# Layer norm, router and first gather of a hybrid trunk, taken half by half and token tile by token tile

## The edit

It does several things in the stretch from the last taps to the first expert.

- Layer norm: channel tiles 4 to 7 get their taps in two pairs; the sum of squares is made by eight matmuls with `mean_w` over all the squares, which leave it on every partition; ScalarE takes the square root and VectorE the reciprocal over 128 x 256; centring and squares go in four pieces. The silu, its hi and its lo part go channel tile by channel tile. The repeated matmuls go from 12, 18, 6 and 20 to 0, 4, 0 and 16.
- Router: the second half of the product is done for token tile 0 first. The residual, the squares, the transposes, the logits (tokens on the partitions at once), the ranking and the pick of tile 0 stand beside the remaining products of tile 1. The 12 and 9 repeated matmuls in this part are gone.
- The gain of the norm moves from the tokens to the gathered columns; the row-wise normed tokens that later experts fetch are made after the first hidden product. The softmax moves behind the split of the fourth expert unit.

The diff, cut to its core ("..." also stands for longer removed runs, whose code is above):

```diff
-            pool.wait_ge(lnv_ready, 1)
-            nc.gpsimd.tensor_tensor(ln_rstd[:], ln_var[:], mhalf[:], ALU.pow).then_inc(lnr_ready, 1)
-            root_of_var(3)
...
+            for t in range(TT):
+                pool.wait_ge(tile_var, t + 1)
+                nc.gpsimd.tensor_tensor(rstd[:, t:t + 1], var[:, t:t + 1], mhalf[:, t:t + 1], ALU.pow).then_inc(tile_rstd, 1)
...
-            for g in range(2):
-                s = slice(4 * g, 4 * g + 4)
-                act.wait_ge(centred, g + 1)
+            act.wait_ge(consts, 6)
+            for h in range(KT // 2):
+                s = slice(2 * h, 2 * h + 2)
+                act.wait_ge(centred, h + 1)
                 nc.scalar.activation(sq[:, s, :], dw[:, s, :], ACT.Square).then_inc(sq_ready, 1)
+            act.wait_ge(var_t, 1)
+            nc.scalar.activation(ln_std[:, :], ps[:, 5, 0:SEQ], ACT.Sqrt, bias=ln_eps[:, 0:1]).then_inc(std_ready, 1)
             for k in range(KT):
                 act.wait_ge(ln_done, k // 2 + 1)
                 nc.scalar.activation(act_c[:, k, :], sq[:, k, :], ACT.Silu, scale=colv[:, k, V_LNG:V_LNG + 1],
                                      bias=colv[:, k, V_LNB:V_LNB + 1]).then_inc(silu_c, 1)
-                if k % 4 == 3:
...
+                act.wait_ge(silu_c, k + 1)
+                nc.scalar.activation(z_hi[:, k, :], act_c[:, k, :], ACT.Copy).then_inc(cz_hi, 1)
...
-            split_hi(U_MOE), split_hi(U_MOE + 1)
...
+            def piece_square(t, c):
+                s = slice(c * NC, (c + 1) * NC)
+                act.wait_ge(res_piece, TT * t + c + 1)
+                nc.scalar.activation(normed_f[:, t, s], res[:, t, s], ACT.Square, scale=D ** -0.5,
+                                     accum_out=ss[:, c, t:t + 1]).then_inc(squares, 1)
+            def routed_evac(b):
                 act.wait_ge(xr_t, b + 1)
-                nc.scalar.activation(routed_t[:, b, :], ps[:, 4 + b, :], ACT.Copy).then_inc(xr_out, 1)
...
+                nc.scalar.activation(routed_t[b], ps[:, 4 + b, :], ACT.Copy).then_inc(xr_out, 1)
+            def tokens_hi(t):
+                act.wait_ge(tile_rstd, t + 1)
+                for c in range(2):
+                    s = slice(c * NC, (c + 1) * NC)
+                    nc.scalar.activation(xs_hi[:, t, s], res[:, t, s], ACT.Copy, scale=rstd[:, t:t + 1]).then_inc(xs_hi_r, 1)
+            split_hi(U_MOE)
+            piece_square(0, 0), piece_square(0, 1)
+            routed_evac(0), routed_evac(1)
+            tokens_hi(0)
+            piece_square(1, 0)
+            split_hi(U_MOE + 1)
+            routed_evac(2)
+            piece_square(1, 1)
+            tokens_hi(1)
...
                 split_hi(first + 2)
-                tokens_in(0)
-                split_hi(first + 3), split_hi(first + 4)
+                for k in range(KT):
+                    act.wait_ge(gathered, k // 4 + 1)
+                    nc.scalar.activation(xe_hi[:, k, :], ps[:, 4 + k // 2, (k % 2) * P:(k % 2 + 1) * P], ACT.Copy,
+                                         scale=colv[:, k, V_FFN + 1:V_FFN + 2]).then_inc(xe0_hi_r, 1)
+                split_hi(first + 3)
+                act.wait_ge(lmax_r, TT)
+                for t in range(TT):
+                    nc.scalar.activation(gate[:, t, :], gate[:, t, :], ACT.Exp, scale=rstd[:, t:t + 1]).then_inc(exp_l, 1)
+                split_hi(first + 4)
...
+            head, pairs = range(4), ((4, 5), (6, 7))
...
-            taps(0, mine[8:])
...
+            taps(head, mine[8:])
+            join_taps(head)
+            for ks in pairs:
+                taps(ks, mine_1)
+                join_taps(ks)
...
             dve.wait_ge(mean_t, 1)
-            for g in range(2):
-                s = slice(4 * g, 4 * g + 4)
-                nc.vector.tensor_tensor(dw[:, s, :], dw[:, s, :], ps[:, 4:5, 0:SEQ].broadcast_to([P, 4, SEQ]),
+            for h in range(KT // 2):
+                s = slice(2 * h, 2 * h + 2)
+                nc.vector.tensor_tensor(dw[:, s, :], dw[:, s, :], ps[:, 4:5, 0:SEQ].broadcast_to([P, 2, SEQ]),
                                         ALU.subtract).then_inc(centred, 1)
-            for g in range(2):
...
+            dve.wait_ge(std_ready, 1)
+            link(nc.vector.reciprocal(ln_rstd[:, :], ln_std[:, :]))
+            def normalise(h):
+                s = slice(2 * h, 2 * h + 2)
+                nc.vector.tensor_tensor(sq[:, s, :], dw[:, s, :], ln_rstd[:, :].unsqueeze(1).broadcast_to([P, 2, SEQ]),
                                         ALU.mult).then_inc(ln_done, 1)
-            for g in range(2):
...
+            def rest_z(k):
+                dve.wait_ge(cz_hi, k + 1)
+                nc.vector.tensor_tensor(z_lo[:, k, :], act_c[:, k, :], z_hi[:, k, :].bitcast(F32), ALU.subtract).then_inc(cz_lo, 1)
+            normalise(0), normalise(1)
+            for k in range(KT):
+                rest_z(k)
+                if k in (1, 3):
+                    normalise(k // 2 + 2)
             split_lo(U_PW2 + 3)
             dve.wait_ge(bias_landed, 16)
             for t in range(TT):
                 ins = nc.vector.tensor_tensor(res[:, t, :], res[:, t, :], bias_row[:, :], ALU.add)
             link(ins)
             split_lo(U_MOE)
-            add_residual(U_MOE, 0, between=U_MOE + 1)
...
+            def add_piece(t, c):
+                if t == 0:
+                    dve.wait_ge(pw_done, c + 1)
+                else:
+                    dve.wait_ge(units_used, U_PW2 + 3 + c)
+                s = slice(c * NC, (c + 1) * NC)
+                nc.vector.tensor_tensor(res[:, t, s], res[:, t, s], ps[:, 2 * t + c, :], ALU.add).then_inc(res_piece, 1)
+            def tile_square(t):
+                dve.wait_ge(squares, 2 * TT * 3 + 2 * (t + 1))
+                nc.vector.scalar_tensor_tensor(out=var[:, t:t + 1], in0=ss[:, 0, t:t + 1], scalar=RMS_EPS, in1=ss[:, 1, t:t + 1],
+                                               op0=ALU.add, op1=ALU.add).then_inc(tile_var, 1)
+            def rest_tokens(t, c):
+                s = slice(c * NC, (c + 1) * NC)
+                dve.wait_ge(xs_hi_r, TT * t + c + 1)
+                nc.vector.scalar_tensor_tensor(out=xs_lo[:, t, s], in0=res[:, t, s], scalar=rstd[:, t:t + 1],
+                                               in1=xs_hi[:, t, s].bitcast(F32), op0=ALU.mult, op1=ALU.subtract).then_inc(xs_lo_r, 1)
+            def rank_tile(t):
+                dve.wait_ge(logits_t, t + 1)
+                link(nc.vector.tensor_copy(logit[:, t, :], ps[:, t, 0:NE]))
                 other = logit[:, t:t + 1, :].broadcast_to([P, NE, NE])
                 own = logit[:, t, :].unsqueeze(2).broadcast_to([P, NE, NE])
-                nc.vector.tensor_tensor(cmp_gt[:, t, :, :], other, own, ALU.is_gt)
...
+                nc.vector.tensor_tensor(beaten[:, t, :, 0:NE], other, own, ALU.is_gt)
+                link(nc.vector.tensor_tensor(beaten[:, t, :, NE:2 * NE], other, own, ALU.is_equal))
+                link(nc.vector.tensor_tensor(beaten[:, t, :, NE:2 * NE], beaten[:, t, :, NE:2 * NE], earlier[:, :, :], ALU.mult))
+                link(nc.vector.tensor_reduce(rank[:, t, :], beaten[:, t, :, :], AX.X, ALU.add))
+                nc.vector.tensor_scalar(chosen[:, t, :], rank[:, t, :], 1.5, None, ALU.is_lt).then_inc(ranked, 1)
+            def first_pick(t):
+                dve.wait_ge(counted, t + 1)
+                link(nc.vector.scalar_tensor_tensor(out=slot[:, t, 0:NE], in0=ps[:, t, 2 * NE:3 * NE], scalar=1.0,
+                                                    in1=chosen[:, t, :], op0=ALU.add, op1=ALU.mult))
+                nc.vector.tensor_scalar(pick[:, t, :], iota[:, 0:P], slot[:, t, 0:1], None, ALU.is_equal).then_inc(pick_r, 1)
+            def keep_logits(t):
+                link(nc.vector.tensor_reduce(small[:, t:t + 1], logit[:, t, :], AX.X, ALU.max))
+                nc.vector.tensor_scalar(gate[:, t, :], logit[:, t, :], small[:, t:t + 1], None, ALU.subtract).then_inc(lmax_r, 1)
+            add_piece(0, 0), add_piece(0, 1)
+            tile_square(0)
+            add_piece(1, 0)
+            dve.wait_ge(consts, 11)
+            rest_tokens(0, 0), rest_tokens(0, 1)
+            rank_tile(0)
+            add_piece(1, 1)
+            dve.wait_ge(ranked, 1)
+            first_pick(0)
+            dve.wait_ge(xr_t, 4)
+            nc.vector.tensor_copy(routed_t[3], ps[:, 7, :]).then_inc(xr_late, 1)
+            tile_square(1)
             link(nc.vector.memset(slot[:, :, NE:NE + 1], -1.0))
-            dve.wait_ge(counted, 1)
...
+            rank_tile(1)
+            rest_tokens(1, 0)
+            dve.wait_ge(ranked, 2)
+            first_pick(1)
+            rest_tokens(1, 1)
+            keep_logits(0), keep_logits(1)
...
-                make_pick(0, None)
-                dve.wait_ge(consts, 11)
+                def first_rest(k):
+                    dve.wait_ge(xe0_hi_r, (k | 1) + 1)
+                    nc.vector.scalar_tensor_tensor(
```

(176 more changed lines are left out.)

161 lines of the change are left out of this document (42 added, 119 removed).

## The computation

```python
# x: (1, 256, 1024) float32; two layers
h = x + recurrent_block(rms_norm(x), ...)          # RG-LRU
h = h + swiglu(rms_norm(h), ffn)                   # d_ff 3584
h = h + conformer_conv_module(rms_norm(h), ...)
h = h + moe_swiglu(rms_norm(h), router, ...)       # 8 experts, top 2, d_ff 3584 each
out = rms_norm(h)

def conformer_conv_module(h, w_pw1, b_pw1, dw_w, dw_b, ln_g, ln_b, w_pw2, b_pw2):
    val, gate = split(h @ w_pw1 + b_pw1)
    u = causal_depthwise_conv(val * sigmoid(gate), dw_w, dw_b)      # 31 taps
    mu = mean(u); var = mean((u - mu) ** 2)                         # over 1024 channels
    u = silu((u - mu) * rsqrt(var + 1e-5) * ln_g + ln_b)
    return u @ w_pw2 + b_pw2                                        # the "pointwise product"

def moe_swiglu(h, router, w_gate_up, w_down):
    logits = h @ router
    vals, idx = top_k(logits, 2); weights = softmax(vals)
    return sum(weight_e * swiglu_e(h) for the two experts chosen)
```

## The kernel as it stood

| stretch of the span, us | what runs | TensorE busy | VectorE busy | ScalarE busy | granted clock |
|---|---|---|---|---|---|
| 409.6 to 458.0 | depthwise taps | 48.40 | 47.28 | 44.07 | 1.00 |
| 458.0 to 480.0 | last taps, layer norm | 19.80 | 13.65 | 8.07 | 0.92 |
| 480.0 to 502.5 | pointwise product | 22.50 | 11.66 | 8.48 | 1.00 |
| 502.5 to 519.0 | RMS norm, router, ranking, gather | 15.52 | 13.42 | 9.46 | 1.00 |
| 519.0 to 535.0 | first expert, first units | 16.00 | 9.72 | 11.72 | 1.00 |
| 557.5 to 574.6 | one step of an expert | 17.10 | 14.76 | 12.42 | 1.00 |

### Its profile

One profiled execution on the slowest core, in us unless ns is written; L12 is line 12 of the kernel. 1 busy time (PEld: TensorE's weight loads), 2 busy tenths in 40 slices (PEclk: granted clock), 3 DMA queues, 4 the chain that ended last, 5 costly groups with the idle time before them and its releaser, 6 DMA issues.

```text
span 1513.0 us, 19458 instructions
## 1 busy us (share of the span) xinstructions
PE 1474.3 (97%) x6989; PEld 1214.5 (80%) x6989; DVE 1170.5 (77%) x940; ACT 980.7 (65%) x834; POOL 46.0 (3%) x46
## 2 busy tenths in 40 slices
PE   8989999999999999999999999999999999999995
PEld 7968888878987778888888888888888888888874
DVE  6775444445896688888888888888888888888895
ACT  5764343434593567777777777777777777777773
POOL 0100000000000100000000000000000000001100
PEclk9999999999999999999999999999999999999998
DMA  9545555554410499999999999999999999999992
GB/s 312 194 141 174 188 187 175 193 178 142 145 51 16 152 328 374 350 371 385 366 363 385 376 347 389 376 350 389 368 357 380 379 357 373 385 374 348 393 387 95
DMA packets 219382, 438.56 MB, mean 290 GB/s; under 512 B 7966, under 2 KB 10014, under 8 KB 219344
## 3 DMA queue, kind: packets, MB, share of 16 engines
q1 hardware_dynamic: 214912, 425.75, 78.4%
q0 software_dynamic: 2896, 10.49, 1.7%
q10 hardware_dynamic: 1536, 1.80, 0.4%
HBM read 432.24 MB, written 5.77 MB: 289 GB/s over the span
## 4 chain that ended last, share of the span: by engine, by line
PE 78%; issue 14%; DVE 3%; ACT 2%; POOL 1%; DMA 1%; DVEq 0%; POOLq 0%; SPq 0%; ACTq 0%
PE ps L1327 24%; PE ps L1329 24%; PE ps L1328 24%; PE ps L1498 3%; PE ps L1426 2%; PE ps L1380 1%; DVE w_lo L793 1%; ACT w_hi L430 1%; DMA y_rows<-normed_f 0%; DMA res<-in_x 0%; PE ps L1338 0%; PE ps L1601 0%; POOL xt_hi L406 0%; POOL xt_lo L406 0%; DVE sq_sum L1016 0%
## 5 line engine op out<-in xcount | busy, mean ns | idle before, releaser
L793 DVE TENSOR_TENSOR w_lo<-raw,w_hi 128x2048 fp32r<-128x2048 f32 x404 | 922.5, 2295 | 251.3 <-ACT w_hi L430 251.0
L430 ACT ACTIVATE w_hi<-raw 128x2048 fp32r<-128x2048 f32 x404 | 773.8, 1919 | 346.3 <-PE ps L1329 341.6
L1327 PE MATMUL ps<-w_lo,xe_hi 128*128 128x512 f32 x896 | 359.9, 402 | 1.5 <-DVE w_lo L793 1.5
L1328 PE MATMUL ps<-w_hi,xe_lo 128*128 128x512 f32 x896 | 353.3, 394 | 0.0
L1329 PE MATMUL ps<-w_hi,xe_hi 128*128 128x512 f32 x896 | 353.3, 394 | 0.0
L1327 PE MATMUL ps<-w_lo,ht_hi 128*128 128x512 f32 x560 | 221.3, 395 | 2.6 <-DVE ht_lo L1126 1.4
L1329 PE MATMUL ps<-w_hi,ht_hi 128*128 128x512 f32 x560 | 221.4, 395 | 0.0
L1328 PE MATMUL ps<-w_hi,ht_lo 128*128 128x512 f32 x560 | 221.0, 395 | 0.0
L1327 PEld LDWEIGHTS ps<-w_lo,xe_hi 128*128 128x128 f32 x896 | 168.9, 189 | 42.1 <-DVE w_lo L793 5.5
L1329 PEld LDWEIGHTS ps<-w_hi,xe_hi 128*128 128x128 f32 x896 | 168.7, 188 | 39.4
L1328 PEld LDWEIGHTS ps<-w_hi,xe_lo 128*128 128x128 f32 x896 | 169.0, 189 | 36.4
(11 more groups left out here) (230 smaller groups left out, 1196.0 us busy)
## 6 DMA issues: line engine op xcount, KB each, us to landing
raw<-in_moe_w_gate_up SPq DMA_DIRECT2D x224, 1024.0 KB, 7.6
raw<-in_moe_w_down SPq DMA_DIRECT2D x112, 1024.0 KB, 7.5
raw<-in_ffn_w_gate_up SPq DMA_DIRECT2D x28, 1024.0 KB, 5.0
raw<-in_ffn_w_down SPq DMA_DIRECT2D x14, 1024.0 KB, 4.9
raw<-in_cnv_w_pw SPq DMA_DIRECT2D x12, 1024.0 KB, 5.0
raw<-in_rec_w_in SPq DMA_DIRECT2D x8, 1024.0 KB, 11.9
raw<-in_rec_w_out SPq DMA_DIRECT2D x4, 1024.0 KB, 5.3
y_rows<-normed_f POOLq DMA_DIRECT2D x7, 512.0 KB, 6.9
```

Of the source, the lines that this page charges most:

```text
L430: nc.scalar.activation(w_hi[:, part, :], raw[:, slot_n, :], ACT.Copy).then_inc(hi_ready, 1)
L793: nc.vector.tensor_tensor(w_lo[:, part, :], raw[:, slot_n, :], w_hi[:, part, :].bitcast(F32), ALU.subtract).then_inc(lo_ready, 1)
L1327: nc.tensor.matmul(dst, sh, ml, start=start, stop=False, skip_group_check=loose)
L1328: nc.tensor.matmul(dst, sl, mh, start=False, stop=False, skip_group_check=loose)
```

## A guess before measuring

The prediction took a chain between engines, with TensorE-bound experts behind it, as the bound; 9 us (layer norm) + 6 (router) - 1 (first expert) = 14, from 1518.0 to 1504 us, range 1498 to 1511.

## Measured

The kernel needs nearly the same time, 0.27% less.

The changed kernel took 1513.87 us (median of 11 runs, 1513.04 to 1517.03) beside 1518.0 us for the kernel before (11 runs, 1516.06 to 1520.49). The ratio is 0.9973, 95% interval 0.9965 to 0.9981: faster by 4 us, where 14 were forecast. In a later comparison the same kernel took 1513.45 us against 1519.12 us, ratio 0.9968 (0.9958 to 0.9978).

A forecast was written before the change was run, and what follows sets the result against it.

The forecast's parts named there:

- What bounds the stretch: Last taps to first expert: a chain between engines, none at its limit; an earlier start ends the kernel earlier one for one.
- The rival: From the follow-ups: expert-unit loads set the pace, an earlier start gains nothing; 1517 to 1518 us with layer norm alone; no chance given.
- Layer norm, 9 us forecast: Taps to product start: without repeated matmuls and the VectorE reduction, the product starts near 471 instead of 480.1, 9 us gained.
- Routing by tiles, 6 us forecast: Product start to first expert: 33 us instead of 39 with tile 0 routed beside the last products, another 6 us gained.
- the clock as what could eat the gain: Layer norm and routing: falling clock, with VectorE late at tile 1's handovers, loses the 14 us and more, 1522 us; slower 0.05.
- First expert's opening, 1 us forecast: First expert's steps: softmax and 2.5 us of normed rows now on VectorE there cost about 1 us.

## Afterwards

### Why the forecast of 14 us became 4

**The main cause.** The new order puts work and a longer wait of TensorE into the opening of the first expert, and that opening takes back 7.0 of the 9.6 us that are won ahead of it. The change starts the first expert 9.6 us earlier, counted from the start of the tap matmuls in the two traces. The opening, from the expert's first product to its second step's transposes, took 38.2 us before and 45.1 us after. The largest single piece is two VectorE instructions, the normed rows, 2.4 us, which the change puts behind the first hidden product and ahead of two splits and the second expert's pick. TensorE waits 4.3 us for this pick instead of 1.9. In the trace after, the 7.0 us come apart so: 3.0 us up to the first hidden product (about 2.2 us of it eleven product matmuls at 0.43 us instead of 0.23 us, an estimate from these two lengths, the rest the exponential, see below), 2.4 us of rows up to the token search, and 1.6 us behind it, where about eight product matmuls ran at 0.43 us. So some 3.2 us are work put there by the change, and some 3.8 us are the low clock. The second large loss is in the routing, which gained 1.1 us and not 6.

The traces repeat this. The same way, from the first expert's first product to the second step's transposes, took 45.1, 45.1 and 45.2 us in the three traces with the rows at this place (the changed kernel twice, and once with 13 repeated matmuls in its routing). It took 41.4, 40.4 and 40.4 us in the three with the rows moved some steps later (alone, with 13 and with 21 repeated matmuls), and 39.7 us in the kernel before with the new layer norm alone, which has neither the rows nor the exponential there, but a fall of the clock behind the second pick.

The times show it less surely. With the two instructions alone moved, the kernel took 1509.9 us (ratio to before 0.9945, 0.9927 to 0.9964), in another comparison than the changed kernel's 1513.9 us (0.9973, 0.9965 to 0.9981) and 1513.5 us (0.9968, 0.9958 to 0.9978). With 21 repeated matmuls as well it took 1510.9 us beside 1513.5 us for the changed kernel. But with 13 repeated matmuls in the routing of both kernels, the one with the rows moved took 1512.0 us and the one without 1511.8 us, timed beside one another: no gain. Why is open; what a run loses ahead of the taps, which neither touches, differs by up to 3.4 us between the traces.

**What bounds the stretch: right for the way to the experts.** The forecast said that a chain between the engines bounds this way, and that an earlier start of the experts carries to the end one for one. The second half holds only behind the opening: from the second step's transposes to the end the two traces take 955.7 and 956.2 us. The rival, that the loads of the expert units set the pace, is out: with the layer norm of the change alone the kernel took 1512.8 us against 1519.7 beside it, where this rival would have left it near the time of before, and TensorE's waits in the first expert name VectorE.

**Layer norm, 9 us forecast: 8.5 us measured.** The product starts 62.0 us behind the start of the taps instead of 70.5. Inside it one price was missing: the reciprocal over 128 x 256 took 1.76 us. And the sixteen repeated matmuls did not set the start, as was thought, but the chain of square root (0.48), reciprocal (1.76), first scaling (0.70), silu, rounding and rest (0.61 + 0.42 + 0.44). Some 0.9 us of the 8.5 are the clock: before, it fell to 0.50 at 474 to 476 us and the twenty repeated matmuls ahead of the product took 5.53 us, where 0.23 us each would be 4.6; after, it stayed at 1.00 through the layer norm. This part alone is worth as much as the whole change: 1512.8 us with it alone (ratio 0.9958, 0.9941 to 0.9975).

**Routing by tiles, 6 us forecast: 1.1 us measured.** From product start to first expert it is 39.1 us before and 37.9 after. The forecast charged nothing for routing tile 0 beside the last products. But the product got longer: its last matmul ends 26.0 us behind the start of its first instead of 22.4, because the first channel tiles come one per 0.94 us from ScalarE and because tile 0's transposes (0.87 us) and eight router products with an 8-column operand (1.68 us) stand between its matmuls. Behind it 12.0 us are left instead of 16.7. So 4.7 us are won and 3.6 us paid. In the same stretch the clock fell to 0.50, from 503 to 516 us of the span in one trace of the changed kernel and from 506 to 514 us in the other, after TensorE had spent its time on transposes and 8-column products with short waits between. The low clock doubled the gather of 24 matmuls (5.21 us) and the first eleven product matmuls of the expert (0.43 us each). A product matmul takes 0.23 us where the granted clock is 1.00 and 0.43 us where it is 0.50, which are 2.4 and 1.2 GHz. The Trainium skill, "TensorE: Matmul & The Clock Gate", section "What's actually happening", gives just these two levels, and the traces agree. It would be wrong to book the whole doubled time as loss, though: with 21 repeated matmuls in the routing the clock stayed at 1.00 up to 530 us and the first expert still started 100.2 us behind the start of the taps. That kernel, which also has the normed rows moved, took 1510.9 us; with the rows moved alone it was 1509.9. The forecast named the clock as what could eat the gain. It did fall, and holding it with repeated matmuls costs about what it gives.

**First expert's opening, 1 us forecast: 7.0 us measured. This is the step that failed most; the 6 us of the routing is the second.** The forecast knew that softmax and 2.5 us of normed rows had moved there and charged about 1 us for both, without saying why most of it should be hidden. In a settled step there is room for it (VectorE is busy 14.8 of 17.1 us). But the opening is not a settled step. VectorE and ScalarE are each in the chain there, every unit split waits for the one before, and an instruction ahead of a split counts in full. The rows counted for 2.4 us and lengthened the wait that the clock then fell behind, which cost 1.6 us more. That the longer wait made the clock fall is likely and not shown: it fell behind the wait of 4.3 us in three traces of three, and behind the wait of 1.9 us in two of five. On ScalarE the exponential stands between the splits of the fourth and fifth unit: from the end of one (518.80 us) to the start of the next (520.61 us) it takes 1.8 us, 1.28 us of it the load of its table. The load of the silu's table that follows (1.28 us) stood in the opening before as well. With the clock held at 1.00 the way from the first product to the first hidden product was still 14.4 us, against 13.6 before and 13.6 with the new layer norm alone, so about 0.8 us are put down to the exponential; before, it ran while TensorE was still in the routing. The Trainium skill, "ScalarE: Activation LUTs", section "What ACT_TABLE_LOAD costs", has 1283 ns for such a load, and the trace agrees (1283 ns). It adds about 1380 ns of drain for every switch; here only 1.31 us lie between the end of the split (518.80 us) and the start of the exponential (520.11 us), load included.

**What stays open.** The two traces differ by 2.1 us from the start of the taps to the end, the medians by 4.1 us. The rest may lie in how often the clock falls in executions that were not traced, which is not shown: the kernel before ran between 0.992 and 0.996 of full clock in the comparisons, over 1520.8 to 1516.1 us. What the low clock of the routing costs by itself was not isolated: every way of holding it added matmuls. Moving the exponential alone was not tried. The three kernels with the rows moved (1509.9 us alone, 1512.0 with 13 and 1510.9 with 21 repeated matmuls) can't be ranked, as their intervals overlap. For the same reason nothing here shows that the routing by tiles is worth anything: the kernel before with the new layer norm alone (1512.8 us, ratio 0.9958, 0.9941 to 0.9975) is not apart from the whole change with the rows moved (1509.9 us, 0.9945, 0.9927 to 0.9964).

### What to carry to other kernels

Work that is taken off one chain is put somewhere; ask whether that place is a settled loop with slack or the opening of one, where every engine is still in the chain and each instruction ahead of a split counts in full. A tile's work put "beside" a product on the same engine lengthens the product by its own time (2.55 of the 3.6 us here), so what the overlap can win is the waiting for the other engines. Change parts one by one: here the layer norm alone gave all of the gain, and the place of two instructions made 3.7 to 4.8 us of the opening in the traces, about as much as the whole change was worth.

### What the runs showed of the hardware

- A wait of 1.9 us of TensorE was followed by a granted clock of 0.50 in two kernels (the new layer norm alone; the changed kernel with the normed rows moved and 21 repeated matmuls) and not in three (before; the rows moved alone; the rows moved with 13 repeated matmuls). A wait of 4.3 us was followed by it in each of three traces. Such a fall cost about 1.6 us.
- VectorE's reciprocal of 128 x 256 took 1.75 us, four times the 0.43 us of a subtraction of the same size. The Trainium skill, "VectorE: DVE Perf Modes", section "First, the fixed hardware budget", says that it is made by an iterative divide with a repeat count of 8; the trace shows the two times and not how they come about.
- Executions of one kernel differ by 4 us and more with their mean granted clock: before, 1516.1 us at 0.996 and 1520.8 us at 0.992.
